# Products of an identity with itself taken out of three stages of a two-block transformer kernel

## The edit

Every call of `keep_busy` is removed, and the function with it. In period 2 of the delta steps the wait ahead of the calls (`s_vc`, the window's values turned) stays once, at slot 0. Nothing else is moved.

```diff
--- before.py
+++ after.py
@@ -250,12 +250,6 @@
                     mm = nc.tensor.matmul(acc[:, h, :], w_lo[:, slot, k, :], hi[:, k, tok], start=False,
                                           stop=k == kts - 1)
             mm.then_inc(block_summed, 1)
-
-        def keep_busy(dst, count):
-
-            for i in range(count):
-                nc.tensor.matmul(dst, identb, identb.unsqueeze(1).to_broadcast([P, dst.shape[1] // P, P]), start=True,
-                                 stop=True)
 
         N_CONV = 12
         Z_BLK, SWZ_BLK, SWQ_BLK, SWK_BLK, SWV_BLK = 13, 17, 21, 25, 26
@@ -542,7 +536,6 @@
                         decay_sums()
                     if c == 25:
                         turn_rows()
-                keep_busy(row_bank[:, :], 10)
 
             @block.scalar
             def _(act):
@@ -1286,13 +1279,8 @@
                     elif kind == "values":
                         values(u)
 
-                value_flat = value_bank.rearrange("p h n -> p (h n)")
-                FIRST_FILL = {1: 1, 3: 3, 5: 1, 7: 2}
-                LAST_FILL = {0: 5, 4: 4, 8: 8}
-
                 pairs(0)
                 gram(0)
-                keep_busy(value_flat, 13)
                 for s in range(PERIODS):
                     z = s - 2
                     for k in range(SLOTS):
@@ -1313,13 +1301,8 @@
                             out_sum(z)
                         if k == 5 and z == NCH - 1:
                             turn_reciprocals()
-                        if s == 0:
-                            keep_busy(value_flat, FIRST_FILL.get(k, 0))
-                        if s == 2 and k < 4:
+                        if s == 2 and k == 0:
                             pe.wait_ge(s_vc, 2)
-                            keep_busy(ptb[:, :], 3)
-                        if s == NCH + 1:
-                            keep_busy(tri[0][:, :], LAST_FILL.get(k, 0))
                         in_slot(s, k)
                     if s + 1 < NCH:
                         gram(s + 1)
@@ -2384,7 +2367,6 @@
                     multiply_block(pe, c, c % 2, acc_d[c % 2], m_hi, m_lo, ready=ready)
                     if b in (2, 4, 6, 8):
                         modulation_sums(pe, b // 2 + 1)
-                keep_busy(lvb[1][:, :], 14)
 
             @block.scalar
             def _(act):
```

## The computation

```python
def first_block(x, ...):
    h = rms_norm(x, norm_w[l])
    proj = h @ w_in[l]                       # the first projection
    ...
    dn = gated_deltanet_bidir(dn_q, dn_k, dn_v, dn_beta, dn_decay, ...)   # the delta steps
    sw = windowed_gqa_with_sinks(sw_q, sw_k, sw_v, ...)
    x = x + mix @ w_out[l]

def second_block(x, c, ...):
    h = rms_norm_2(x, norm1_g[l]) * (1 + sc1) + sh1
    proj = h @ w_in[l]                       # the second projection
    ...
    x = x + g1 * (mixed @ w_out[l])
    ...
    x = x + g2 * ((jax.nn.silu(u_gate) * u_val) @ w_down[l])

# one chunk of 64 tokens of the delta rule
def step(state, inp):
    v_new = u_i - w_i @ state
    o = (q_i * exp(g_i)) @ state + a_i @ v_new
    state = state * exp(g_last) + (k_i * exp(g_last - g_i)).T @ v_new
```

## Where the time went without the edit

| what | value |
|---|---|
| time, median of 3 runs | 2025.77 us (2023.9 to 2027.08) |
| time of the profiled execution | 2022.26 us |
| span of the profiled execution | 2020.5 us |
| TensorE (PE) busy | 1962.9 us, 97% of the span |
| VectorE (DVE) busy | 1349.4 us, 67% |
| ScalarE (ACT) busy | 822.0 us, 41% |
| mean granted clock of TensorE | 0.994 |

### Profiler output for the unedited kernel

One profiled execution on the slowest core, in us unless ns is written; L12 is line 12 of the kernel. 1 busy time (PEld: TensorE's weight loads), 2 busy tenths in 40 slices (PEclk: granted clock), 3 DMA queues, 4 the chain that ended last, 5 costly groups with the idle time before them and its releaser, 6 DMA issues. The chain is left out here.

```text
span 2020.5 us, 34151 instructions
## 1 busy us (share of the span) xinstructions
PE 1962.9 (97%) x13883; PEld 1547.6 (77%) x13883; DVE 1349.4 (67%) x2152; ACT 822.0 (41%) x1536; POOL 371.9 (18%) x314
## 2 busy tenths in 40 slices
PE   7999999999999999999999899999999999999998
PEld 5888886577777687887676566787888888888886
DVE  5775333877776678564443566458988888877886
ACT  5122322443455335123222676355444444444342
POOL 4000001332333445011120461541000000000000
PEclk9999999999999899999999999999999999999999
DMA  5213324000000856821221410523322222269553
GB/s 213 65 43 86 90 87 150 2 2 3 2 2 3 296 175 240 300 90 36 62 83 53 177 43 2 167 84 135 105 74 93 84 73 94 84 224 349 192 193 136
DMA packets 192544, 221.82 MB, mean 110 GB/s; under 512 B 14256, under 2 KB 142212, under 8 KB 191748
## 3 DMA queue, kind: packets, MB, share of 16 engines
q1 hardware_dynamic: 182670, 191.19, 28.7%
q0 software_dynamic: 4784, 17.83, 2.2%
q10 hardware_dynamic: 4934, 10.61, 1.4%
HBM read 177.14 MB, written 42.47 MB: 109 GB/s over the span
## 5 line engine op out<-in xcount | busy, mean ns | idle before, releaser
L228 ACT ACTIVATE w_hi<-w_stage 128x1024 fp32r<-128x1024 f32 x90 | 95.4, 1060 | 319.5 <-PE mix_acc L250 124.4
L236 DVE TENSOR_TENSOR w_lo<-w_stage,w_hi 128x1024 fp32r<-128x1024 f32 x90 | 113.9, 1266 | 96.2 <-ACT w_hi L228 96.2
L248 PE MATMUL mix_acc<-mix_hi,w_hi 128*128 128x512 f32 x432 | 174.5, 404 | 0.0
L250 PE MATMUL mix_acc<-mix_hi,w_lo 128*128 128x512 f32 x432 | 168.9, 391 | 0.0
L249 PE MATMUL mix_acc<-m_lo,w_hi 128*128 128x512 f32 x432 | 168.3, 390 | 0.0
L248 PE MATMUL acc<-h_hi,w_hi 128*128 128x512 f32 x400 | 156.8, 392 | 0.9 <-issue 0.9
L250 PE MATMUL acc<-h_hi,w_lo 128*128 128x512 f32 x400 | 155.8, 390 | 0.0
L249 PE MATMUL acc<-h_lo,w_hi 128*128 128x512 f32 x400 | 155.6, 389 | 0.0
L1781 PE MATMUL mix_acc<-mix_hi,w_hi 128*128 128x512 f32 x320 | 129.4, 404 | 2.5 <-DVE m_lo L2072 2.5
L1782 PE MATMUL mix_acc<-m_lo,w_hi 128*128 128x512 f32 x320 | 125.9, 393 | 0.0
L1783 PE MATMUL mix_acc<-mix_hi,w_lo 128*128 128x512 f32 x320 | 125.8, 393 | 0.0
(11 more groups left out here) (503 smaller groups left out, 4964.7 us busy)
## 6 DMA issues: line engine op xcount, KB each, us to landing
w_stage<-in_w_in SPq DMA_DIRECT2D x48, 512.0 KB, 4.5
w_stage<-in_w_up SPq DMA_DIRECT2D x44, 512.0 KB, 4.6
w_stage<-in_w_out SPq DMA_DIRECT2D x32, 512.0 KB, 3.8
w_ada<-in_w_ada SPq DMA_DIRECT2D x32, 512.0 KB, 5.1
w_stage<-in_w_down SPq DMA_DIRECT2D x14, 1024.0 KB, 5.2
a_stage<-hidden_spill SPq DMA_DIRECT2D x12, 1024.0 KB, 6.6
hidden_spill<-hidden SPq DMA_DIRECT2D x22, 512.0 KB, 2.6
spill<-y_tok POOLq DMA_DIRECT2D x21, 512.0 KB, 5.1
```

Source lines behind the costliest of these rows:

```text
L228: nc.scalar.activation(w_hi[:, slot], w_stage[:, slot], ACT.Copy).then_inc(w_hi_ready, 1)
L236: nc.vector.tensor_tensor(lo, w_stage[:, slot, 0:lo.shape[1]], hi.bitcast(F32), ALU.subtract).then_inc(w_lo_ready, 1)
L248: nc.tensor.matmul(acc[:, h, :], w_hi[:, slot, k, :], hi[:, k, tok], start=k == 0, stop=False)
L250: mm = nc.tensor.matmul(acc[:, h, :], w_lo[:, slot, k, :], hi[:, k, tok], start=False, stop=k == kts - 1)
```

## On the chip

The edit hardly moved the run time (+0.27%).

The kernel without the 73 products takes 2028.90 us, the median of 20 runs (2024.75 to 2038.15), against 2024.72 us before (20 runs, 2020.67 to 2029.10). The ratio is 1.0027, with a 95% interval of 1.0018 to 1.0036: slower by 4 to 7 us. The two medians alone differ by 4.18 us, a ratio of 1.0021, which lies within that interval. The profiled execution took 2029.87 us with a span of 2028.1 us, 7.6 us over the span of before; its mean granted clock is 0.983 (0.994 before).

What follows compares the result with a forecast made beforehand. TensorE was taken to bound the kernel nearly everywhere, with in-order TensorE in the delta steps and engines meeting between stages setting the pace where the change acts. Clock losses of 7 us less 2 us removed gave +5: 2031 us, range 2023 to 2040.

Steps and rivals of the forecast that it cites:

- Slower by 5 us, since half clock at the start of the delta steps costs more than the removed time: Whole kernel: clock losses of 7 us less 2 us of removed time give +5 us; chance of slower 0.53.
- Half clock for about ten microseconds there, 4 us lost: Start of the delta steps: about ten microseconds at half clock, with some 5 us of on-path TensorE work, lose 4 us.
- About 2 us lost from 378 to 390 us, part of it hidden: Delta steps, 378 to 390 us: thinly used TensorE loses about 2 us to the clock, part hidden behind VectorE.
- 2 us gained from removed time: First hand-over 0.8 us, second about as much, delta steps under 1 us: 2 us together come off the path.
- No more than 1 us lost after the last delta step and at the second hand-over: After the last delta step and second hand-over: the clock falls already before the change, so at most 1 us is lost.
- If the clock stays at 1.00, 2022 us: Rival, whole kernel: clock holds or its loss hides in waits, only removed time remains, 2022 us; chance of faster 0.1.

## Afterwards

### Why the prediction was right, and where its steps were off

The main cause of the slowdown is the granted clock of TensorE at the start of the delta steps. Without the 20 products of the first period of that stage (13 behind its first gram products, 7 in its slots) the engine falls to 1.2 GHz near 338.5 us and stays there until 362 us. The gram products, which open each chunk (`tri<-conv_in`), of chunk 2 then start 43.55 us behind those of chunk 0 instead of 37.07. It was shown from both sides: these 20 alone taken out of the kernel before made it slower by 0.21% (0.12 to 0.30), and put back alone into the changed kernel they left 0.09% (-0.04 to 0.21) of the 0.27%. Put back together with the 12 products of period 2 they left nothing that shows: ratio 0.9998 (0.9986 to 1.0011).

**Slower by 5 us, since half clock at the start of the delta steps costs more than the removed time.** Held. Measured were 1.0027 (1.0018 to 1.0036), 4 to 7 us, and 2028.90 us, with 2031 predicted. That the sum came out so near is in part luck: the first of its terms was too small by 2.5 us, and the second was a loss where the profile of the changed kernel has a gain. The Trainium skill, page "TensorE: Matmul & The Clock Gate", section "What's actually happening", names two states of the clock, 1.2 and 2.4 GHz, set by how busy the array has been recently; this trace agrees in the two levels: its stretches read 0.50 or 1.00, and a value between only where the clock falls or returns.

**Half clock for about ten microseconds there, 4 us lost.** The mechanism was right and the term too small. The fall lasted 24 us, and the loss up to chunk 2 was 6.48 us in the profile of the changed kernel, 6.52 us with only the 20 taken out. The step that failed is the length: it was taken as the stretch in which TensorE is thinly used, but at half clock the engine became busy without a gap from 346 us on, and the clock still took until 362 us to return. In another execution, of a kernel with the same instructions up to that point, it returned at 352 us, and chunk 2 came 39.79 us behind chunk 0.

**About 2 us lost from 378 to 390 us, part of it hidden.** Wrong as one number. These are the microseconds in which period 2 has its 12 products. Where the clock stays at 1.00, leaving them out gains 1.16 us (22.10 against 23.26 us from chunk 2 to chunk 3). Where it falls, that distance is 28.67 to 30.28 us, a loss of 5.4 to 7.0 us. The clock did not fall there in the profiles of the changed kernel and of the one with the 20 put back, and it fell in three others without the 12 (with only the 14 products at the second hand-over, only the 13 or only the 7 put back); in none of the four profiles with the 12 did it fall. A fall that comes in some executions also fits the wider spread: the changed kernel takes 2024.75 us with a mean clock of 0.986 and 2038.15 us with 0.979, while the kernel with only the 20 taken out, which has the 12, spreads over 6.4 us. But the kernel before, which has the 12 too, spreads over 6.8 to 10.5 us in its four series, and the executions that took longest have no trace, so that the fall came in them is argued and not shown. In the three profiles the first fall had ended by 359 us, in the changed kernel at 362, and with the 20 put back there was neither a first fall nor a second; what decides the second is open.

**2 us gained from removed time.** About right in sum, not in its parts. The first hand-over gave 0.4 us, not 0.8: from the start of the last product of the projection to the gram products of chunk 0 it takes 3.02 us instead of 3.41. The 0.8 us came from taking VectorE's last instruction as what the next stage would wait for in the products' place; but the first product of that stage starts 0.72 us behind it (335.96 to 336.68), where it started 0.30 us behind the last of the removed products (336.96 to 337.26). The second gave 0.6 us at first: from the last product of the second projection to the first products behind it 3.78 us instead of 4.38. The delta steps gave 1.16 us in period 2.

**No more than 1 us lost after the last delta step and at the second hand-over.** Right in the end. From chunk 15 to the last product of the second projection it takes 498.94 and 499.35 us in the two profiles with the 17 products of the last slots, and 497.18 to 498.87 us in the seven without. At the second hand-over more was lost for a moment: from the last product of the second projection to the 8 score products behind it 12.38 us instead of 10.24, and with the 14 products alone put back again 10.23 (without them two other profiles had 11.20 and 9.63). Ten microseconds on it is no longer there: 19.92 to 20.92 us without the 14, 20.05 to 20.73 with them. TensorE waits in that stretch for ScalarE and GpSimd, and a late start shortens such a wait: the product that waits 2.07 us for GpSimd in the kernel before waits 0.46 us in the changed one, and starts 15.94 us behind the last product of the projection instead of 15.53.

**If the clock stays at 1.00, 2022 us.** This, the strongest way to the other side, was not taken, and its sum is wrong: the 2 us of removed time off the 2025.77 us of before give 2023.8 us, not 2022. The 2 us themselves are near what the profiles show for the hand-overs and period 2, 0.4 + 0.6 + 1.16 us.

Not explained are 1.97 us of the 7.6 us between the two profiles, from the second projection to the end. That stretch takes 896.71 to 901.75 us in the six profiles without the 14 products at its start and 896.97 to 898.58 in the three with them, so nothing can be read from one pair. Nor is it explained why the clock fell for some 3 us at 485 us, in periods with no changed instruction, which cost 1.52 us of that difference.

### What to carry to other kernels

Products without a use can still carry time: ask of each group whether the clock stays up without it, stretch by stretch, and price it by the same instructions at both levels (0.66 against 1.06 us here). Of the 73, 32 in two thin stretches of a TensorE-bound stage together held the 0.27% of the time; 20 of them alone account for 0.21%, and what the 12 add is not told apart by time. The 41 at the hand-overs and in the last slots held none that shows. A group that is cut in half may hold nothing: with the 13 products behind the first gram products put back alone, or the 7 in the slots alone, the clock fell all the same, and neither kernel was faster than the one without any.

### What the runs showed of the hardware beyond that

A TensorE that is busy without a gap by its records is not thereby at full clock: from 346 to 362 us the rows of the changed kernel say 2.00 of 2.00 busy at 0.50. The time of return differed between executions with the same instructions up to that point, 352 us in one and 362 us in another, and so a fall of the same origin cost 2.7 us in one profile and 6.5 in another, up to chunk 2. The Trainium skill, page "TensorE: Matmul & The Clock Gate", section "What's actually happening", says that the point of transition is not tied to the start of a kernel and varies from run to run, by about half a microsecond either way. The traces agree in kind and not in size: here it was ten microseconds, and the measurement decides. Nor is a long idle gap needed for a fall: with 13 of the products put back in the wait of 4 us at the start of the delta steps, no gap from 337 to 345 us was longer than 1.03 us, and the clock fell near 345 us all the same. The hand-over before it left TensorE idle for 2.08 us up to 336.07 us, but so it did with all 20 put back, where the clock held.
